# Grouped-query keys in two unpadded tiles with 64-row scores, and a new order in the key and query halves of the attention layer

### What is the reference?

```python
def _attn_project(h, w_in, q_norm, k_norm, q_a_norm, w_q_b, kv_a_norm, pos):
    u = h @ w_in
    q = _rmsnorm(u[..., :o1].reshape(bsz, length, GQA_HEADS, GQA_HEAD_DIM), q_norm)
    k = _rmsnorm(u[..., o1:o2].reshape(bsz, length, GQA_KV_HEADS, GQA_HEAD_DIM), k_norm)
    v = u[..., o2:o3].reshape(bsz, length, GQA_KV_HEADS, GQA_HEAD_DIM)
    mq = (_rmsnorm(u[..., o3:o4], q_a_norm) @ w_q_b).reshape(bsz, length, MLA_HEADS, MLA_NOPE + MLA_ROPE)
...
    if pos is not None:
        q = _rope_2d(q, pos)
        k = _rope_2d(k, pos)
...
def _attend(q, k, v, scale):
...
        sc = jnp.einsum("bqhgd,bthd->bhgqt", qblk, k, preferred_element_type=jnp.float32) * scale
        p = jax.nn.softmax(sc, axis=-1).astype(v.dtype)
        return jnp.einsum("bhgqt,bthd->bqhgd", p, v)
```

### Which lines change?

Keys are kept in two tiles without zeros: head g lies in rows 0 to 63 of one and 64 to 127 of the other, and a score matmul takes only the 64 rows of its head. The freed memory takes the second set of key tables and one buffer of the rotary rows, so that the query tables are loaded right after the last key tables. The value copies of latent blocks go from VectorE to ScalarE. In the query half the banks of the later products, their place in TensorE's and ScalarE's order, and VectorE's order of scales, swaps and adds are new. Two waits of the attention loop are gone: of the fourth exponential, and of the writes of even heads. The diff, with surrounding lines cut:

```diff
@@ -381,13 +381,13 @@
-    rk = [[sb("rk%d%d" % (i, j), [128, 512], F32, at=at + j * 2048) for j in range(4)] for i, at in enumerate((o, X0))]
+    rk = [[sb("rk%d%d" % (i, j), [128, 512], F32, at=at + j * 2048) for j in range(4)] for i, at in enumerate((o, o + 20480 + 2 * NK * 2))]
...
     o += 2 * 10240
-    KG = sb("KG", [128, 4, NK], BF16, at=o)
+    KG = sb("KG", [128, 2, NK], BF16, at=o)
@@ -415,7 +415,7 @@
     qab = [sb("qab%d" % i, [128, 3, 512], BF16, at=X0 + 25088 + i * 3072) for i in range(2)]
-    rpf = [sb("rpf0", [128, 512], F32, at=X0 + 23040), tpost[1]]
+    rpf = [sb("rpf0", [128, 512], F32, at=F0 + 20480 + 2 * NK * 2 + 8192), tpost[1]]
@@ -439,8 +439,8 @@
-    bqb = {who: Banks((i,), book) for who, i in (("q0", 0), ("q1", 1), ("q2", 2), ("q3", 3), ("qst", 4), ("a0", 6), ("a1", 7), ("a2", 0),
-                                                 ("n0", 1), ("n1", 2), ("ast", 3), ("n2", 4), ("n3", 5), ("r0", 1), ("r1", 2))}
+    bqb = {who: Banks((i,), book) for who, i in (("q0", 0), ("q1", 1), ("q2", 2), ("q3", 3), ("qst", 4), ("a0", 6), ("a1", 7), ("a2", 4),
+                                                 ("n0", 0), ("n1", 1), ("ast", 2), ("n2", 5), ("n3", 3), ("r0", 2), ("r1", 3))}
@@ -956,7 +956,7 @@
             pe.matmul(ps[b][:, :n], blk64_b[:], sqb[0][:, 0, :n], start=True, stop=True).then_inc(*ks.inc(("k", gt)))
-            b = bkv["v"].take(("v", gt), kd, ("v", gt))
+            b = bkv["v"].take(("v", gt), kd if v else ka, ("v", gt))
@@ -1017,13 +1017,16 @@
             head_sums(2)
-            for c in (1, 2):
-                q_project("a%d" % c, wqa, c, ("qa", gt, c), qd, ("qa", gt, c))
+            q_project("a1", wqa, 1, ("qa", gt, 1), qd, ("qa", gt, 1))
...
                 for p in range(2):
+                    latent_nope(bi - 1, p)
+            q_project("a2", wqa, 2, ("qa", gt, 2), qd, ("qa", gt, 2))
+            if bi:
+                for p in range(2, 4):
@@ -1033,8 +1036,6 @@
             if bi:
-                for p in range(2, 4):
-                    latent_nope(bi - 1, p)
@@ -1055,7 +1056,8 @@
                     pe.wait_ge(*kdup.at("all"))
-                kt, q = KG[:, h // 4 * 2 + h % 2, :], QG[grp][:, p, lt:lt + n]
+                r0 = 64 * (h % 2)
+                kt, q = KG[r0:r0 + 64, h // 4 ^ h % 2, :], QG[grp][r0:r0 + 64, p, lt:lt + n]
@@ -1371,6 +1373,12 @@
             act.activation(krf_of(gt)[64:96, r0:r0 + n], ps[bkv["kr"].of[("kr", gt)]][64:96, :n], AF.Copy).then_inc(*ka.inc(("krf", gt)))
+            if v == 0:
+                act.wait_ge(*km.at(("v", gt)))
+                pv = ps[bkv["v"].of[("v", gt)]][:, 0:n].rearrange("p (t g d) -> p t g d", t=n // 128, g=2)
+                for g in range(2):
+                    act.activation(VG[:, 2 + gt // 128:2 + (gt + n) // 128, 128 * g:128 * g + 64], pv[:, :, g, :], AF.Copy
+                                   ).then_inc(*ka.inc(("v", gt)))
@@ -1428,9 +1436,12 @@
             a_square(1)
+            if bi:
+                for p in range(2):
+                    latent_nope(bi - 1, p)
...
             if bi:
-                for p in range(2):
+                for p in range(2, 4):
@@ -1455,8 +1464,6 @@
                 act.wait_ge(*pvm.at(u - 4))
-            if u == 3:
-                act.wait_ge(*qd.at("all"))
@@ -1762,10 +1769,7 @@
             dve.wait_ge(*kd.at(("kb", gt)))
-            for g in range(2):
-                r0 = 64 * g
-                dve.tensor_tensor(KG[r0:r0 + 64, 3 * g, k0:k0 + n], tmpf[1][r0:r0 + 64, :n], tmpf[2][r0:r0 + 64, :n], ALU.add
-                                  ).then_inc(*kd.inc(("kdone", gt)))
+            dve.tensor_tensor(KG[:, 0, k0:k0 + n], tmpf[1][:, :n], tmpf[2][:, :n], ALU.add).then_inc(*kd.inc(("kdone", gt)))
@@ -1797,20 +1801,18 @@
                 dve.scalar_tensor_tensor(kout[:, c0:c0 + n], p, cv("kn"), rsb[0][:, :n], ALU.mult, ALU.mult).then_inc(*kd.inc(("kn", gt)))
-            dve.wait_ge(*km.at(("v", gt)))
-            nv = n // 128
-            pv = ps[bkv["v"].of[("v", gt)]][:, 0:n].rearrange("p (t g d) -> p t g d", t=nv, g=2)
             if v:
+                dve.wait_ge(*km.at(("v", gt)))
+                nv = n // 128
+                pv = ps[bkv["v"].of[("v", gt)]][:, 0:n].rearrange("p (t g d) -> p t g d", t=nv, g=2)
                 dve.tensor_copy(vout[:, c0 // 128:c0 // 128 + nv, :].rearrange("p t (g d) -> p t g d", g=2), pv).then_inc(*kd.inc(("vo", gt)))
-            for g in range(2):
-                dve.tensor_copy(VG[:, k0 // 128:k0 // 128 + nv, 128 * g:128 * g + 64], pv[:, :, g, :]).then_inc(*kd.inc(("v", gt)))
+                for g in range(2):
+                    dve.tensor_copy(VG[:, k0 // 128:k0 // 128 + nv, 128 * g:128 * g + 64], pv[:, :, g, :]).then_inc(*kd.inc(("v", gt)))
...
             else:
-                for g in range(2):
-                    r0 = 64 * g
-                    dve.tensor_copy(KG[r0:r0 + 64, 3 * g, k0:k0 + n], kout[r0:r0 + 64, c0:c0 + n]).then_inc(*kd.inc(("kdone", gt)))
+                dve.tensor_copy(KG[:, 0, k0:k0 + n], kout[:, c0:c0 + n]).then_inc(*kd.inc(("kdone", gt)))
@@ -1862,16 +1864,28 @@
-            for c0 in (0, 2):
-                q_scale(c0)
-                q_scale(c0 + 1)
-                if v == 0:
-                    q_swap(c0)
-                    q_swap(c0 + 1)
-                    q_add(c0)
-                    q_add(c0 + 1)
+            q_scale(0)
+            q_scale(1)
+            if v == 0:
+                q_swap(0)
+                q_swap(1)
+                if bi == 0:
+                    dve.wait_ge(*o_st.at("all"))
+                    dve.wait_ge(*okr_st.at(2304))
+                    dve.wait_ge(*kp.at(("r", 1536)))
+                q_add(0)
+            q_scale(2)
+            if v == 0:
+                q_add(1)
+            q_scale(3)
+            if v == 0:
+                q_swap(2)
+                q_swap(3)
...
                 latent_scale(c)
+            if v == 0:
+                q_add(2)
+                q_add(3)
@@ -1894,9 +1908,6 @@
             dve.wait_ge(*rcp.at(j))
-            if who == "g" and h % 2 == 0:
-
-                dve.wait_ge(*sm.at(LAST_UNIT[j + 1]))
@@ -1924,11 +1935,7 @@
                 invert(j)
-                if not (HEADS[j][0] == "g" and HEADS[j][2] % 2 == 0):
-                    write(j)
-            for j in done_at.get(u - 1, ()):
-                if HEADS[j][0] == "g" and HEADS[j][2] % 2 == 1:
-                    write(j - 1)
+                write(j)
@@ -2040,16 +2047,11 @@
-        pool.memset(KG[64:128, 0, :], 0.0).then_inc(*vm1.inc("z0"))
-        pool.memset(KG[64:128, 2, :], 0.0).then_inc(*vm1.inc("z2"))
-        pool.memset(KG[0:64, 1, :], 0.0).then_inc(*vm1.inc("z1"))
-        pool.memset(KG[0:64, 3, :], 0.0).then_inc(*vm1.inc("z3"))
-        pool.wait_ge(*vm1.at("z3"))
...
                 r0 = 64 * par
-                pool.dma_start(out=KG[r0:r0 + 64, 2 * g + par, 0:256], in_=ckT_d[r0:r0 + 64, g, :]).then_inc(*cst_ld.inc("k", 16))
+                pool.dma_start(out=KG[r0:r0 + 64, g ^ par, 0:256], in_=ckT_d[r0:r0 + 64, g, :]).then_inc(*cst_ld.inc("k", 16))
@@ -2071,7 +2073,7 @@
             pool.dma_start(out=KG[64:128, 1, k0:k0 + n], in_=KG[0:64, 0, k0:k0 + n]).then_inc(*kdup.inc((gt, 0), 16))
-            pool.dma_start(out=KG[0:64, 2, k0:k0 + n], in_=KG[64:128, 3, k0:k0 + n]).then_inc(*kdup.inc("all", 16))
+            pool.dma_start(out=KG[0:64, 1, k0:k0 + n], in_=KG[64:128, 0, k0:k0 + n]).then_inc(*kdup.inc("all", 16))
@@ -2147,10 +2149,7 @@
                 sp.wait_ge(*dnm.at((0, 1, 2304)))
-            elif i == 1:
-                sp.wait_ge(*nt.at((jobs[last_pp - 2][0], 7)))
-                sp.wait_ge(*x_st[(last_pp - 2) % 2].at(jobs[last_pp - 2][0]))
-            else:
+            elif i >= 2:
@@ -2232,6 +2231,10 @@
         rope_k(1536)
+        sp.wait_ge(*nt.at((jobs[last_pp - 2][0], 7)))
+        sp.wait_ge(*x_st[(last_pp - 2) % 2].at(jobs[last_pp - 2][0]))
+        for i in range(2):
+            rope_q(LAT_BLOCKS[i][0])
@@ -2239,13 +2242,6 @@
-        for no in (last_pp - 2, last_pp - 1):
-            sp.wait_ge(*nt.at((jobs[no][0], 7)))
-            sp.wait_ge(*x_st[no % 2].at(jobs[no][0]))
-        sp.wait_ge(*kd.at(("rdone", 1536)))
-        sp.wait_ge(*kp.at(("r", 1536)))
-        for i in range(2):
-            rope_q(LAT_BLOCKS[i][0])
...
```

### What does the profiler show before the change?

The page is one execution under the profiler, slowest core; times in us unless marked ns, Lnnn a source line. Parts: engine busy times, 40 slices in busy tenths (PEclk is TensorE's granted clock), DMA queues, the critical chain, the costliest instruction groups (busy, mean ns, idle before and its releaser), DMA issues.

```text
span 2576.8 us, 39108 instructions; the slowest of 8 cores (2555.3 to 2576.8 us)
## 1 busy us (share of the span) xinstructions
PE 2365.2 (92%) x13152; PEld 1182.5 (46%) x13152; DVE 1141.0 (44%) x1692; ACT 1331.4 (52%) x1836; POOL 176.0 (7%) x254
## 2 busy tenths in 40 slices
PE   1879999899999999886799999999999899999997
PEld 0345545455554554543333333333345455555544
DVE  4422537632005421556655566777557621034204
ACT  2533448441125412554689999999967611132122
POOL 1000000111000000323300000000000000000000
PEclk9889999999999999988899999999999999999999
DMA  9652443999335842541100000000145643447512
GB/s 200 131 99 41 99 91 122 199 174 171 63 62 131 160 82 58 131 113 50 37 6 1 1 1 1 1 1 1 33 123 153 171 100 57 74 98 173 116 34 98
DMA packets 106414, 222.78 MB, mean 86 GB/s; under 512 B 15856, under 2 KB 40912, under 8 KB 105840
## 3 DMA queue, kind: packets, MB, share of 16 engines
q0 software_dynamic: 28640, 109.70, 25.7%
q1 hardware_dynamic: 77584, 110.58, 13.8%
HBM read 277.94 MB, written 43.06 MB: 125 GB/s over the span
## 4 chain that ended last, share of the span: by engine, by line
PE 79%; DVE 6%; DMA 5%; ACT 4%; issue 4%; POOL 1%; SPq 1%; DVEq 0%; ACTq 0%; POOLq 0%
PE psum L728 26%; PE psum L1067 10%; PE psum L1085 9%; PE psum L746 7%; PE psum L765 7%; PE psum L703 5%; PE psum L651 2%; DMA xblk<-x 2%; PE psum L815 2%; PE psum L800 2%; PE psum L1002 1%; PE psum L826 1%; PE psum L857 1%; DMA awb<-ada_w 1%; DVE ntmp L1890 1%
## 5 line engine op out<-in xcount | busy, mean ns | idle before, releaser
L728 PE MATMUL psum<-HB,wgu 128*128 128x512 bf16 (+1 forms) x4224 | 784.3, 347 | 0.0
L1462 ACT ACTIVATE pT<-psum 128x1024 bf16<-128x1024 f32 (+1 forms) x608 | 560.5, 999 | 34.4 <-PE psum L1067 26.4
L728 PEld LDWEIGHTS psum<-HB,wgu 128*128 128x128 bf16 x4224 | 414.3, 99 | 351.7 <-issue 13.6
L1584 DVE TENSOR_TENSOR actb<-psum,tmpf 128x512 bf16<-128x512 f32 (+1 forms) x264 | 158.7, 602 | 685.4 <-PE psum L728 608.7
L1218 ACT ACTIVATE tmpf<-psum 128x512 f32<-128x512 f32 (+1 forms) x264 | 137.5, 522 | 431.3 <-PE psum L728 430.8
L1890 DVE RECIPROCAL ntmp<-psum 64x512 f32<-64x512 f32 x80 | 268.4, 3355 | 155.9 <-PE psum L1085 155.1
L746 PE MATMUL psum<-actb,wdb 128*128 128x512 bf16 (+1 forms) x1056 | 190.7, 344 | 0.7 <-DVE actb L1584 0.7
L1067 PE MATMUL psum<-QG,KG 128*128 128x512 bf16 (+1 forms) x608 | 179.4, 376 | 8.8 <-ACT pT L1462 4.9
L1085 PE MATMUL psum<-pT,VG 128*128 128x512 bf16 (+1 forms) x608 | 178.7, 376 | 4.4 <-DVE QG L1901 4.4
L1085 PE MATMUL psum<-pT,VM 128*128 128x512 bf16 (+1 forms) x608 | 177.5, 373 | 4.3 <-DVE HB L1901 4.0
L1067 PE MATMUL psum<-HB,KM 96*128 96x512 bf16 (+1 forms) x608 | 176.9, 371 | 3.5 <-issue 1.7
(11 more groups left out here) (250 smaller groups left out, 2372.7 us busy)
## 6 DMA issues: line engine op xcount, KB each, us to landing
wgu<-wgu POOLq DMA_DIRECT2D x88, 512.0 KB, 7.7
x_scr<-xblk SPq DMA_DIRECT2D x12, 2048.0 KB, 8.1
xblk<-x_scr SPq DMA_DIRECT2D x12, 2048.0 KB, 21.2
xblk<-x SPq DMA_DIRECT2D x8, 2048.0 KB, 13.1
wdb<-wdn POOLq DMA_DIRECT2D x20, 704.0 KB, 7.6
awbx<-ada_w POOLq DMA_DIRECT2D x24, 512.0 KB, 13.6
wdl<-wdn POOLq DMA_DIRECT2D x12, 704.0 KB, 12.2
awb<-ada_w POOLq DMA_DIRECT2D x16, 512.0 KB, 14.0
```

The lines of the kernel that those rows point to most:

```text
L728: i = pe.matmul(ps[b][:, :n], wgu[s][:, kc, half * 128:(half + 1) * 128], HB[gi][:, kc, lt:lt + n], start=(kc == 0), stop=(kc == 7))
L1462: act.activation(pT[u % 4][:, :, :n], psum[:, b:b + 2, :n], AF.Exp, scale=0.125 if HEADS[j][0] == "g" else 96.0 ** -0.5).then_inc(*pe_x.in ...
L1584: dve.tensor_tensor(actb[:, hc, lt:lt + n], ps[ffn_bank(l, gi).of[("u", l, hc, gt)]][:, :n], tmpf[t_i % 4][:, :n], ALU.mult).then_inc(*hid ...
```

### What were the times without the change?

| | before |
|---|---|
| time, median of 3 | 2573.45 us (2571.75 to 2883.8) |
| profiled execution | 2578.38 us, span 2576.8 us, cores 2555.3 to 2576.8 us |
| PE, ACT, DVE busy | 2365.2, 1331.4, 1141.0 us |
| granted clock, mean per core | 0.971 to 0.981 |
| key half (about 1069 to 1143 us) | granted clock 0.81 from 1085 to 1115 us |
| query half (about 1143 to 1285 us) | granted clock 0.78, 0.74, 1.00, 0.78, 0.90 in five stretches from 1143 on |
| grouped-query attention, 1310 to 1590 us | of 280 us, PE 272.1, ACT 269.35, DVE 171.0 busy, clock 1.00 |

### Did it help?

Slower: a run takes 8.2% more time than it did.

The kernel after takes 2788.19 us (median of 5, 2781.05 to 2939.78) against 2575.09 us before (median of 5): the ratio is 1.0817, with a 95% interval of 1.0801 to 1.0834. In some executions of either kernel the cores of one die show a lower granted clock and the time is some per cent longer (the highest figures here); ratios leave those out. The profiled execution of after has a span of 2779.5 us against 2576.8 us.

A forecast was written before the change was run, and what follows sets the result against it. Attention was taken as bound by ScalarE (0.92 us per unit, TensorE 0.86), with savings in the halves' waiting. Terms 14 + 10 + 6 + 4 + 3 = 37 us gave 2537 us, 8 times in 10 between 2516 and 2560.

The forecast's parts named there:

- the price of the narrower score matmuls: Attention loop: 96-row score matmuls cost what 128-row ones do (371 and 376 ns), so 64 rows should save nothing.
- The way to a slower kernel that the prediction named: Attention: width or row-half changes cost TensorE 0.35 us per unit, losing 88 us, ending at 2625; slower by over 2%: 0.04.
- the key and query halves: Less waiting: 6 us in the key half; 14 us (tables) and 10 us (banks, scales) in the query half.
- The loading of the query tables: Query half: tables loaded in the key half no longer hold anything up; 14 us off, with some clock regained.
- The wait on the latent scales: Query half: this 10.1 us wait and 7.0 us for query banks should shrink; another 10 us off together, VectorE limiting.
- the start of attention: Start of attention: ScalarE no longer waits 4.1 us at the fourth unit; 4 us in the sum.
- The 3 us of the head writes: Attention: head writes without their extra wait give 3 us.

### Why was the prediction wrong?

The prediction was 2537 us, a gain of 37; the kernel took 2788 us, a loss of 213. A loss of over 2% had been given a chance of 0.04.

- **The step that failed** was the price of the narrower score matmuls: 64 rows were taken to cost what wider ones cost, so that grouped-query attention would lose nothing, read off equal durations at 96 and 128 rows (371 and 376 ns) in the profile before. That held between 96 and 128 rows and broke at 64. The main cause of the outcome is the lower granted clock that they bring: for about 440 us of grouped-query attention it was 0.50 (1.2 GHz) with TensorE busy all the time. With 128-row scores put back and all else of the change kept but one removed wait, the clock was 1.00 (2.4 GHz) and the kernel took 2541.5 us; with 64-row scores alone in the kernel before it was 0.50 again and the kernel took 2806.0 us, against 2586.8 us on that chip. Grouped-query attention, 296.8 us before, took 521.4 us.
- **Two costs, by size.** Each change between 64-row and 128-row matmuls took about 0.1 us more: value pairs began 0.53 us after score pairs instead of 0.43. A kernel with 64 rows in only one score matmul of each pair paid for these changes at clock 1.00; its grouped-query attention took some 42 us longer than before. Cores that kept the clock at 1.00 with both scores at 64 rows paid 0.13 us per unit, which makes 40 us for 304 units. Taking 40 off the stage's 225 us leaves about 185 us for the clock. This is a difference between runs, an estimate good to some 10 us.
- **The way to a slower kernel that the prediction named** was the first of these costs: changes of width at 0.35 us per unit, guessed, which would end at 2625 us. Measured are 0.21 us per unit of TensorE. It did not have the clock, which costs more than four times as much.
- **Why the clock stayed low.** The stage is entered at the lower clock in before too (0.83 from 1280 to 1310 us), and full-row units bring it up at about 1298 us. Streams with both scores at 64 rows did not bring it up in 440 us, and six cores that ran their first scores at the higher clock lost it within 3 us. It rose on all eight cores only after full-row latent products had joined them, within 3 us of the first; with the row edit alone in the kernel before it took 0.9 to 28 us. That these products are the reason is read from this order of time and was not tested. Entering at 1.00 helped only in part: with the first 100 units at 128 rows, five cores of eight still fell to 0.50, each directly behind a wait of about 0.9 us, while 128-row streams kept 1.00 through waits of up to 1.2 us. Why 64-row scores do this is not shown. The Trainium skill (TensorE: Matmul & The Clock Gate, Part 1) names two settings of TensorE's clock, half and full, and ties them to how busy TensorE has been. The two settings are what the trace shows (0.50 and 1.00). But TensorE is counted as 100% busy at 0.50 for hundreds of microseconds here, so on that the measurement decides: being busy by the profile was not enough.
- **What was expected of the halves.** 30 us were expected of the key and query halves (6 and 24), and the trace gives 5.2 and 16.7; so the query half was put too high as well. The loading of the query tables worked: a wait of 12.6 us became 2.2. The wait on the latent scales, 10.1 us, went too. But the new order moved waits as well: those of the latent query products for VectorE rose from 7.0 to 11.6 us, and the rotary ones now wait 8.3 us for ScalarE's roots.
- **The other terms.** 4 us were expected at the start of attention, and ScalarE's wait of 4.1 us there is gone; with 128-row scores the stage is 6.1 us shorter than before (290.7 us against 296.8). The 3 us of the head writes are shown by no run, as that run had their wait back. So 34 us of the 37 can be compared with it, and its three stages give 28 (5, 17 and 6, medians of eight cores). Its whole time is 1.5% below before, some 40 us, with an interval of about 26 to 54; that this lies close to 37 is in part luck.

### What carries over to other kernels?

Leaving zeros out of a matmul's rows can cost time even where the durations show no difference. Here, beside full-row matmuls, 64-row scores cost 0.1 us at each change of width and kept the granted clock at 0.50, while the padded ones ran at 1.00. Before narrowing matmuls in a long loop, run that one edit alone and look at the granted clock and at the distance between starts, not at the busy share, which went up here. Keep memory and order changes apart from it. The rest of this change was worth 1.5% with 128-row scores, but on two key tiles whose scores then mix two heads; keeping the zeros takes the memory of the four-tile layout again, into which the tables were moved, and what is left of the gain then was not measured.

### What did the runs show of the hardware that was not expected?

- At full TensorE activity by the profile (115.00 of 115 us) the granted clock can stay at 0.50; the unedited value matmuls slow down with it (178.7 to 277.8 us).
- The change between 64-row and 128-row matmuls cost about 0.1 us at either clock (0.53 against 0.43 us for a pair at 1.00; 0.97 against 0.85 us at 0.50); between 96 and 128 rows there was no such cost (0.43 us). The Trainium skill (TensorE: Matmul & The Clock Gate, "Why this matters for your kernels") says that a single matmul of 32 rows takes the same time as one of 128; for 64 rows the trace agrees on the length (0.60 us for two, against 0.59) and not for the distance to the next of another width.
- With 128-row scores in the first 100 units and 64-row ones behind them, the same kernel held the clock on three cores and lost it on five, which spread the cores from 2577.5 to 2678.2 us. Each of the five lost it directly behind a wait of about 0.9 us.
